# A decoder layer on one core: mask products moved to the end of the sample's score sums, query blocks spread over every eighth slot, and a row ring that grows at slots 60 and 92

## The chip, the cores and the metric

The kernel runs on one core of a Trainium2 chip. The metric is the device time of one execution in microseconds (us), lower is better. TensorE is called PE in the profile, VectorE DVE, ScalarE ACT, GpSimd POOL and SyncE SP.

## The reference, cut to what matters

One inference step of one decoder layer, for 256 prompt tokens and 32 sample tokens (8 sequences of 4 tokens, each with 1,024 cached keys). Two parts of it are touched by the change.

The sample's attention: an indexer picks the 256 best keys of each sample token, and the softmax runs over these keys alone. The kernel does this with a mask that is added to the logits (0 for a picked key, -1e30 for another).

```python
sel = top_k(index_score, 256)
logits = einsum('qngd,qsnd->qngs', q, k[sel]) * HEAD_DIM ** -0.5
p = softmax(logits)
o = einsum('qngs,qsnd->qngd', p, v[sel])
```

The expert layer (PEER): each token makes 8 queries, the product of two lists of keys gives each query its best 16 of 16,384 experts, and each expert is one row of a table `u` and one of a table `v`:

```python
q = (hb @ w_q).reshape(T, 8, 2, 128)
s = einsum('thpd,phkd->thpk', q, sub_keys)
e, g = the 16 best sums of one key of each half, their softmax
act = gelu(einsum('thkd,td->thk', u_tab[e], hb))
y = einsum('thk,thkd->td', g * act, v_tab[e])
```

## The kernel before, in words

Each engine has its own list of instructions, written out by hand in program order, and the engines meet at semaphores. The program has two stages: everything up to the expert layer's first expert (some 430 us), and a loop of 288 slots (the rest).

**The sample's score sums.** `sample_scores(G)` (line 737) is called for G = 0 and 1, four sequences each. It takes three PSUM banks of a ring (G = 0 from DVE's ring `V`, G = 1 from ACT's ring `A`). Its first products are the mask's: `rep_bf` times `mbS` (lines 743 and 745, bf16), which open the sums with `start=True`. Then come eight products of queries and cached keys (line 754) and one of the new keys (line 755), whose last one closes the sums. PE waits once for the mask, `mbS_ready`, ahead of both calls. DVE then takes the maxima (`sample_max`, lines 1599 to 1602) of G = 0 and G = 1, copies one held bank of the output convolution (line 1623), sums (`sample_sum`, line 1609) and copies turned probabilities (lines 1627 and 1630). ACT takes the exponentials (line 1222). PE transposes the probabilities (`turn_probs`, line 768) and multiplies them by the values (`sample_values`, line 784). The next stages on PE, the attention's output and the output projection (lines 819 and 831), wait for that.

**The loop of slots.** A slot is one expert of each of 128 tokens: slots 0 to 127 belong to the first 128 prompt tokens, 128 to 255 to the second, and 256 to 287 to the sample (four groups of tokens side by side). For each slot:

- POOL asks for 128 table rows with one indirect DMA (`ask`, line 1072): row `eidx` of `u` and `v` side by side, 2,048 float32 for each of 128 partitions, 1.05 MB. Below, this is called a row. It goes to buffer `home[i]` of a ring `pairs`.
- DVE multiplies the `u` half by the token and sums (`dot`, line 1842). ACT makes the weight and a diagonal matrix of it (`weigh`, lines 1276 to 1281). PE multiplies the diagonal by the `v` half into PSUM (lines 958 and 960), four instructions of 512 columns, and tells `v_used`.
- `ask(i)` waits for `v_used` of the slot that last had this buffer. The ring has 7 buffers at first, and it grows to 9 and to 11. The four new buffers lie where weights of the query projection lay, so the first request for each of them waits for another thing: buffers 7 and 8 for the end of query block 11, buffers 9 and 10 for the end of query block 15. POOL makes its requests strictly in order of slots.

The query projection is 16 blocks (`query_block(j)`, line 889, 16 instructions on PE, line 897). Blocks 2, 3, 0, 1 and 4 are done ahead of slot 0, in that order, and blocks 5 to 15 at every sixth slot from slot 4, ahead of that slot's own products. ACT copies each out of PSUM (line 1286). A unit of experts (one head of the first 128 tokens) needs two blocks: `score_unit` (line 861) makes its scores on PE and `route`, on DVE in 16 steps between the dots, picks its experts. `ROUTE_PLAN` says how many steps follow each dot, and `SCORED` the slot from which a unit's steps may begin. `LATE` is a list of slots with other small PE work: residual rows, the second gate, scores of the later tokens. At slot `H2_REST` PE turns the later tokens' inputs for DVE.

`keep_busy(A, 4)` (line 935) is four products of 288 columns that nothing reads, between the last block and slot 0.

Of the kernel before, what the change touches and what calls it, by code (L numbers as in the profile page):

```python
# [18 lines left out]
P = 128  # L19
D = 1024  # L20
DC = D // P
SEQ = 256
NB, NS = 8, 4
NSM = NB * NS
TOK = SEQ + NSM
PAST, PAGE = 1024, 128
# [12 lines left out]
NKEY = PAST + NSM  # L39
PH, PK, PTOP = 8, 128, 16  # L40
# [160 lines left out]
def layer_program(nc, key_rows, cache_v, index_rows, page_table, b_ada, peer_sub_keys, peer_uv, consts, weight_rows, front_rows,  # L201
# [3 lines left out]
    with ExitStack() as ctx:  # L205
# [6 lines left out]

        WSLOT = DC * 512
        NW = 2
        ALL_ROWS, RING = 11, ((0, 7), (50, 9), (74, 11))
        RESIDUAL = 278
        HEAD = PTOP
        ROUNDS = sum(SLOTS)
# [8 lines left out]
        rep_bf = sb("rep_bf", [NSM, 2 * P], BF16)  # L227
# [96 lines left out]
        mbS = part(NKEY // 2).bitcast(BF16)[0:NSM]  # L324
# [14 lines left out]
        kT = qkbuf[:, 0:TOK]  # L339
        kiT = qkbuf[:, TOK:2 * TOK]  # L340
        QIs = qkbuf[:, 2 * TOK:2 * TOK + 2 * NB * 32].rearrange("p (v q) -> p v q", v=2)
        Qs = qkbuf[:, 2 * TOK + 2 * NB * 32:2 * TOK + 3 * NB * 32]
# [14 lines left out]
        def small(n):  # L357
# [48 lines left out]
        mbS_ready, oT_ready, gates_ready, conv_in, a_ready, tail_ready, tail_row = (  # L406
            sem("mbS_ready"), sem("oT_ready"), sem("gates_ready"), sem("conv_in"), sem("a_ready"), sem("tail_ready"),
            sem("tail_row"))
# [41 lines left out]
        units = [(0, h, 1) for h in range(PH)] + [(t, h, 2) for t in range(1, 3) for h in range(0, SLOTS[t] // HEAD, 2)]  # L450
        first_slot = [sum(SLOTS[0:t]) + HEAD * h for t, h, _ in units]
        CONV_FILL = (7, 1)
        SUB_ORDER = (0, 2, 1, 3)
        BLOCKS_FIRST = (2, 3, 0, 1, 4)
        BLOCK_AT = {4 + 6 * n: 5 + n for n in range(11)}
        SCORE_AT = {5 + 12 * n: 2 + n for n in range(6)}
        LATE = list(range(67, 67 + 2 * 15, 2))
        H2_COPY, H2_REST = 60, 100
        ROUTE_STEPS = 16
        SCORED = [0, 0] + [j + 2 for j in SCORE_AT] + [LATE[k] + 2 for k in range(4, 9)]  # L460
        ROUTE_PLAN, ROUTED_AT = [], [0]
        left = ROUTE_STEPS
        for i in range(ROUNDS):
            n, unit = 0, len(ROUTED_AT)
            while unit < len(units) and i >= SCORED[unit] and n < (2 if unit < 4 else 1):
                n, left = n + 1, left - 1
                if not left:
                    ROUTED_AT.append(i)
                    unit, left = unit + 1, ROUTE_STEPS
            ROUTE_PLAN.append(n)  # L470
# [4 lines left out]
        for i in range(ROUNDS):  # L475
            n = [rows for first, rows in RING if first <= i][-1]
# [11 lines left out]
        logit_bank, sum_bank = {}, []  # L488
# [6 lines left out]
        def _(pe):  # L495
            A, V = Banks(bankA, a_full, a_free), Banks(bankD, d_full, d_free)

            pe.wait_ge(in_front, 16)
            def keep_busy(ring, n):

                if ring.n >= len(ring.banks):
                    pe.wait_ge(ring.free, ring.n - len(ring.banks) + 1)
                for _ in range(n):
                    pe.matmul(ring.banks[ring.n % len(ring.banks)][:, 0:TOK], ones[:, :], xT[:, 0, :], start=True, stop=True)
# [49 lines left out]
            for name in ("q", "kvw", "qi"):  # L554
# [7 lines left out]
                for k in range(DC):  # L562
                    q = k % 4
                    pe.wait_ge(h_ready, k + 1)
                    mm = pe.matmul(b[32 * q:32 * q + 32, 0:width], hT[:, k, SEQ:TOK], w[:, k, :], start=(k < 4), stop=(k >= 4),  # L565
                                   skip_group_check=True)
                A.close(mm)
                for t in range(2):
                    b = A.open(pe)
                    for k in range(DC):  # L570
                        mm = pe.matmul(b[:, 0:width], hT[:, k, COLS[t]:COLS[t] + P], w[:, k, :], start=(k == 0), stop=(k == DC - 1))  # L571
# [54 lines left out]
            for gg in range(2):  # L626
                mm = pe.matmul(b[:, NH * gg:NH * gg + NH], cv["rep"][0:NSM, gg * P:(gg + 1) * P], wis[0:NSM, 2, :],
                               start=True, stop=True)
# [5 lines left out]
            for G, ring in enumerate((V, A)):  # L634
                sbank = [ring.open(pe) for _ in range(3)]
                index_bank.append(sbank)
                for half in range(2):
                    for v in range(2):
                        for b4 in range(4):
                            bb = 4 * G + b4  # L640
# [4 lines left out]
                mm = pe.matmul(sbank[2][:, 0:NSM], QIs[:, 0, G * P:(G + 1) * P], kiT[:, SEQ:TOK], start=True, stop=True)  # L645
# [17 lines left out]
            for t in range(2):  # L663
# [6 lines left out]
                for hp in range(NH // 2):  # L670
                    b = A.open(pe)
                    for j in range(2):
                        mm = pe.matmul(b[:, j * W:(j + 1) * W], qiTz[:, 2 * hp + j, :], kiT[:, 0:W], start=True, stop=True)
# [3 lines left out]
                for hp in range(NH // 2):  # L677
                    b = V.open(pe)
                    logit_bank[t, hp] = b
                    for j in range(2):  # L680
                        pe.matmul(b[:, j * W:(j + 1) * W], qTz[:, 2 * hp + j, :], kT[:, 0:W], start=True, stop=False)
                        mm = pe.matmul(b[:, j * W:(j + 1) * W], ident_bf[:, :], mbP[:, 0:W], start=False, stop=True)
# [4 lines left out]
                for q in range(NH * per // 4):  # L687
                    b = A.open(pe)
                    for j in range(4):
                        mm = pe.transpose(b[:, j * P:(j + 1) * P], probs[:, (4 * q + j) * P:(4 * q + j + 1) * P], ident)  # L690
# [4 lines left out]
                for h in range(NH):  # L695
                    for c in range(per):
                        kv = zbuf[:, c, Z_V + (h // NG) * HD:Z_V + (h // NG + 1) * HD]
                        mm = pe.matmul(b[:, h * HD:(h + 1) * HD], probsT[:, (h * per + c) * P:(h * per + c + 1) * P], kv,  # L698
                                       start=(c == 0), stop=(c == per - 1))
# [6 lines left out]
                for gg in range(NG):  # L706
                    mm = pe.transpose(b[:, gg * P:(gg + 1) * P], orow[:, gg * P:(gg + 1) * P], ident)
# [14 lines left out]
            def conv_out(n):  # L722

                for j in [next(conv_blocks) for _ in range(n)]:
                    if j == 0:
                        pe.wait_ge(a_ready, 1)
                        slot[0] = weights(pe, g)
                    b = A.open(pe)
                    for k in range(4):
                        mm = pe.matmul(b[:, 0:TOK], slot[0][:, k, j * P:(j + 1) * P], aT[:, k, 0:TOK], start=(k == 0), stop=(k == 3))  # L730
                    A.close(mm)
                released[g] = (a_full, A.n)

            conv_out(CONV_FILL[0])

            pe.wait_ge(mbS_ready, 1)
            def sample_scores(G):

                ring = (V, A)[G]
                sbank = [ring.open(pe) for _ in range(3)]  # L740
                logit_bank[2, G] = sbank
                for half in range(2):
                    pe.matmul(sbank[half][:, :], rep_bf[:, G * P:(G + 1) * P], mbS[:, 512 * half:512 * half + 512], start=True,
                              stop=False, skip_group_check=True)
                pe.matmul(sbank[2][:, 0:NSM], rep_bf[:, G * P:(G + 1) * P], mbS[:, PAST:NKEY], start=True, stop=False,
                          skip_group_check=True)
                for half in range(2):
                    for b4 in range(4):
                        bb = 4 * G + b4
                        if half == 0:  # L750
                            pe.wait_ge(k_landed[bb], 16 * NPG)
                        at16 = sbank[half][32 * b4:32 * b4 + 32, :].rearrange("r (e g s) -> r e g s", e=4, g=NPG)
                        keys = keys_of(bb).rearrange("d (g e s) -> d e g s", g=NPG, e=NPG)[:, 4 * half:4 * half + 4]
                        pe.matmul(at16, Qs[:, bb * 32:(bb + 1) * 32], keys, start=False, stop=(b4 == 3), skip_group_check=True)
                mm = pe.matmul(sbank[2][:, 0:NSM], Qs[:, G * P:(G + 1) * P], kT[:, SEQ:TOK], start=False, stop=True,
                               skip_group_check=True)
                ring.close(mm, 3)
                scored.append((ring.full, ring.n))
# [32 lines left out]

            sample_scores(0)
            sample_scores(1)
            conv_out(CONV_FILL[1])
            conv_held.append((bankA[(A.n - 1) % 4], A.n))
            turn_probs(0)
# [5 lines left out]
            for G in range(2):  # L802
                mm = pe.transpose(b[:, G * P:(G + 1) * P], orowS[:, G * P:(G + 1) * P], ident)
# [4 lines left out]
            for c in range(CC):  # L808
                mm = pe.transpose(b[0:18, c * P:(c + 1) * P], tails[:, c, :], ident)
# [6 lines left out]
            for j in range(DC):  # L816
                b = V.open(pe)
                for k in range(4):
                    mm = pe.matmul(b[:, 0:TOK], w[:, k, j * P:(j + 1) * P], oT[:, k, 0:TOK], start=(k == 0), stop=(k == 3))  # L819
# [4 lines left out]
            for j in range(DC):  # L824
# [3 lines left out]
                for k in range(DC):  # L828
                    if j == 0:
                        pe.wait_ge(mix_ready, k + 1)  # L830
                    mm = pe.matmul(b[:, 0:TOK], w[:, k, (j % 4) * P:(j % 4 + 1) * P], mixT[:, k, :], start=(k == 0), stop=(k == DC - 1))  # L831
# [100 lines left out]
                        mm = pe.transpose(b[0:ROWS[t], q * P:(q + 1) * P], xT[:, 4 * half + q, COLS[t]:COLS[t] + ROWS[t]], ident)  # L932
                    A.close(mm)

            keep_busy(A, 4)
            for j, (t, s) in enumerate(slots):
                acc = bankD[2 * (t % 2):2 * (t % 2) + 2]
                if j in BLOCK_AT:
# [142 lines left out]
        def _(act):  # L1081
# [201 lines left out]
            def copy_query(j, a, e):  # L1283

                b = A.take(act)
                L.tell(act.activation(qpT[:, j, a:e], b[:, a:e], ACT.Copy), qp_ready)
                act.sem_inc(a_free, 1)
# [5 lines left out]
            L.tell(act.activation(std_row, b[:, 0:24], ACT.Copy), std_turned)  # L1293
            act.sem_inc(a_free, 1)
            L.tell(act.activation(nmax[:, 0:1], ident[:, 0:1], ACT.Exp))
            for j in BLOCKS_FIRST[:-1]:
                copy_query(j, P if j < 2 else 0, TOK)
                if j == 3:
                    copy_scores()
                    exps(0)  # L1300
                    L.tell(act.activation(nmax[:, 0:1], ident[:, 0:1], ACT.Gelu_apprx_tanh))
# [17 lines left out]
            for j in range(ROUNDS):  # L1319
                if j in EXP_AT:  # L1320
                    exps(EXP_AT[j])
                weigh(j)
                if j == 0:
                    copy_query(BLOCKS_FIRST[-1], 0, TOK)
                if j - 1 in BLOCK_AT:
                    copy_query(BLOCK_AT[j - 1], 0, TOK)
                if j - 1 in SCORE_AT:
                    copy_scores()
                if j - 1 in LATE:
                    late(LATE.index(j - 1))  # L1330

# [572 lines left out]
```

## Time and profile before

| what | value |
|---|---|
| median of 3 runs | 1167.31 us (1164.89 to 1168.9) |
| profiled execution, its own time | 1169.03 us |
| its span in the trace | 1167.2 us |
| mean granted clock of TensorE | 0.959 |
| PE busy | 967.7 us (83%) |
| DVE busy | 716.9 us (61%) |
| ACT busy | 416.1 us (36%) |
| POOL busy | 378.5 us (32%) |
| HBM read | 377.75 MB |

The span runs from the first to the last instruction; the execution's own time lies 1.8 us above it. Times of rows are counted from the span's start. A slice of the profile's page is a fortieth of the span, 29.2 us. PE's busy time counts a matmul until its modelled end, so a full PE is not one at its peak.

### The profile page before, as it was taken

How to read it: one execution, taken by the hardware profiler on the slowest of the kernel's cores; microseconds unless marked ns; L12 is line 12 of the kernel's file. 1: busy time of each engine (PE TensorE's matmuls, PEld its weight loads, DVE VectorE, ACT ScalarE, POOL GpSimd, SP SyncE). 2: the span in 40 equal slices, each digit the busy share in tenths (PEclk: the TensorE clock that was granted, in tenths of full speed). 3: DMA queues.
4: the chain of work that ended last, by engine and by line, in shares of the span. 5: the costliest groups of instructions: out<-in, count | busy, mean ns of one | idle time of the engine just before them, and what ended most of it. 6: DMA issues, size and time to landing. Idle time of an engine off the chain costs nothing.

```text
span 1167.2 us, 11138 instructions
## 1 busy us (share of the span) xinstructions
PE 967.7 (83%) x3288; PEld 490.0 (42%) x3288; DVE 716.9 (61%) x1782; ACT 416.1 (36%) x1120; POOL 378.5 (32%) x410
## 2 busy tenths in 40 slices
PE   5948998931999999999999987787787887777787
PEld 2413776721667785555444532232222222222222
DVE  1205688685705478766676678788884454444544
ACT  2101231300114135555455554434434433434343
POOL 0470105074020023334333433343333333333330
PEclk9967999875999999999999999989999999999999
DMA  9812314342664379999999999999999999999994
GB/s 372 349 55 105 126 73 186 111 160 80 259 273 182 144 304 386 420 421 421 421 421 421 421 422 421 422 422 421 421 422 421 422 422 421 422 421 421 422 421 170
DMA packets 52497, 380.06 MB, mean 326 GB/s; under 512 B 7139, under 2 KB 7315, under 8 KB 11094
## 3 DMA queue, kind: packets, MB, share of 16 engines
q0 software_dynamic: 46016, 312.90, 65.3%
q1 hardware_dynamic: 6134, 66.11, 14.4%
q8 instruction: 26, 0.43, 0.1%
q10 hardware_dynamic: 288, 0.35, 0.1%
q14 instruction: 33, 0.27, 0.1%
HBM read 377.75 MB, written 1.59 MB: 325 GB/s over the span
## 4 chain that ended last, share of the span: by engine, by line
PE 42%; DMA 41%; DVE 6%; another core or an unknown queue 4%; issue 4%; ACT 3%; POOL 0%; SPq 0%; DVEq 0%; ACTq 0%; POOLq 0%
DMA big<-peer_uv,oT 37%; PE twoA L593 7%; PE twoD L958 7%; PE twoD L960 6%; PE twoA L897 4%; PE twoA L571 3%; PE twoD L831 3%; DMA big<-weight_rows 3%; DVE big L1842 2%; PE twoA L565 2%; PE twoD L819 1%; DMA r<-peer_uv,oT 1%; PE twoA L513 1%; PE twoA L730 1%
## 5 line engine op out<-in xcount | busy, mean ns | idle before, releaser
L1072 POOL DMA_INDIRECT big<-peer_uv,oT x259 | 245.4, 948 | 482.9 <-PE twoD L960 370.2
L958 PE MATMUL twoD<-big 128*128 128x512 f32 x518 | 284.2, 631 | 99.5 <-ACT big L1281 98.9
L1842 DVE CUSTOM_DVE_ANT_0 big<-big,twoA 128x1024 f32<-128x1024 f32 x146 | 178.2, 1221 | 144.2 <-DMA big<-peer_uv,oT 142.3
L960 PE MATMUL twoD<-big 128*128 128x512 f32 x518 | 266.7, 597 | 0.0
L1276 ACT ACTIVATE oT<-oT,wsel 128x1 f32<-128x1 f32 x288 | 84.6, 294 | 319.4 <-DVE oT L1842 316.0
L958 PEld LDWEIGHTS twoD<-big 128*128 128x128 f32 x518 | 83.8, 189 | 270.7 <-ACT big L1281 235.5
L1842 DVE CUSTOM_DVE_ANT_0 big<-big,twoD 128x1024 f32<-128x1024 f32 x113 | 137.9, 1221 | 70.8 <-DMA big<-peer_uv,oT 68.4
L960 PEld LDWEIGHTS twoD<-big 128*128 128x128 f32 x518 | 99.2, 191 | 125.2 <-issue 125.2
L593 PE MATMUL twoA<-hT,big 128*128 128x288 f32 x448 | 117.2, 417 | 6.2 <-issue 6.1
L1281 ACT ACTIVATE big<-ctab,oT 128x128 f32<-128x128 f32 x288 | 115.7, 402 | 9.4
L593 PEld LDWEIGHTS twoA<-hT,big 128*128 128x128 f32 x448 | 85.1, 194 | 34.5 <-issue 12.3
L1278 ACT ACTIVATE oT<-oT,zall 128x1 f32<-128x1 f32 x288 | 84.9, 295 | 9.5
L1019 POOL DMA_INDIRECT r<-key_rows,key_at x40 | 37.9, 946 | 40.3 <-PE twoD L698 28.4
L897 PE MATMUL twoA<-hT,big 128*128 128x288 f32 (+1 forms) x192 | 45.6, 393 | 0.0
L1019 POOL DMA_INDIRECT big<-index_rows,index_at x32 | 30.3, 947 | 46.9 <-DVE index_at L1395 37.4
L523 PE MATMUL twoA<-ctab,r 128*128 128x9 f32 x80 | 10.8, 265 | 41.6 <-ACT r L1091 41.6
L1072 POOL DMA_INDIRECT r<-peer_uv,oT x29 | 27.4, 945 | 42.6 <-PE twoD L960 38.1
L897 PEld LDWEIGHTS twoA<-hT,big 128*128 128x128 f32 x192 | 35.3, 193 | 12.1 <-issue 4.4
L571 PE MATMUL twoA<-big,hT 128*128 128x512 f32 (+1 forms) x96 | 38.9, 565 | 0.0
L958 PE MATMUL twoD<-r,big 128*128 128x512 f32 x58 | 31.4, 624 | 9.0 <-ACT big L1281 8.9
L1437 DVE TENSOR_TENSOR r<-zall 128x640 f32<-128x640 f32 (+1 forms) x3 | 2.5, 822 | 58.2 <-ACTq L1124 58.1
L513 PE MATMUL twoA<-big,fronts 128*32 128x512 f32 x192 | 24.8, 637 | 14.1 <-DMA big<-weight_rows 14.1
(340 smaller groups left out, 1058.8 us busy)
## 6 DMA issues: line engine op xcount, KB each, us to landing
big<-weight_rows SPq DMA_DIRECT2D x24, 2048.0 KB
big<-weight_rows SPq DMA_DIRECT2D x8, 1024.0 KB, 4.7
big<-peer_uv,oT POOLq DMA_INDIRECT x259
r<-weight_rows SPq DMA_DIRECT2D x1, 2048.0 KB, 13.2
big<-weight_rows SPq DMA_DIRECT2D x1, 1312.0 KB
xT<-token_rows SPq DMA_DIRECT2D x1, 1152.0 KB, 7.8
out_y_prompt<-r SPq DMA_DIRECT2D x2, 512.0 KB
r<-key_rows,key_at POOLq DMA_INDIRECT x40
```

Source lines behind the costliest of these rows:

```text
L513: mm = pe.matmul(b[32 * q:32 * q + 32, :], cT[:, k, :], w[:, k, :], start=(k < 4), stop=(k >= 4), skip_group_check=True)
L571: mm = pe.matmul(b[:, 0:width], hT[:, k, COLS[t]:COLS[t] + P], w[:, k, :], start=(k == 0), stop=(k == DC - 1))
L593: mm = pe.matmul(b[:, 0:TOK], w[:, k, j * P:(j + 1) * P], hT[:, k, 0:TOK], start=(k == 0), stop=(k == DC - 1))
L897: mm = pe.matmul(b[:, begin:TOK], w[:, k, (j % 4) * P:(j % 4 + 1) * P], hT[:, k, begin:TOK], start=(k == 0), stop=(k == DC - 1))
L958: pe.matmul(acc[0][:, :], diag[j % NDG], row[:, 0:512], start=(s == 0), stop=(s == SLOTS[t] - 1), skip_group_check=True)
L960: mm = pe.matmul(acc[1][:, :], diag[j % NDG], row[:, 512:D], start=(s == 0), stop=(s == SLOTS[t] - 1), skip_group_check=True)
L1019: pool.indirect_dma_start(dst, None, src, bass.IndirectOffsetOnAxis(ap=at, axis=0)).then_inc(done, 16)
L1072: pool.indirect_dma_start(pairs[home[i]], None, peer_uv, bass.IndirectOffsetOnAxis(ap=eidx[:, t, s:s + 1], axis=0)).then_inc(row_in[home[i ...
L1276: L.tell(act.activation(w, w, ACT.Gelu_apprx_tanh, scale=token_scale[:, 8 * t:8 * t + 1]))
L1278: L.tell(act.activation(w, w, ACT.Copy, scale=gate[:, t, s:s + 1]))
L1281: act.activation(diag[j % NDG], ident, ACT.Copy, scale=w).then_inc(diag_ready, 1)
L1842: dve.tensor_tensor_reduce(out=row, in0=row, in1=h2tok[t][:, :], scale=1.0, scalar=0.0, op0=ALU.mult, op1=ALU.add, accum_out=dots[:, t, s: ...
```

## The change

Four things change.

1. `sample_scores(G)` begins with the key products, which now open the sums. The mask's products are in a function of their own, `sample_mask(G)`, which closes them. PE runs both calls of `sample_scores`, then waits for `mbS_ready`, and then runs both masks.
2. Query block 4 goes from its place ahead of slot 0 to slot 2, and the later ones lie at every eighth slot: block 4 + n at slot 2 + 8n. Block 11 so goes from slot 40 to 58, and block 15 from 64 to 90. The scores of units 2 to 7 go from slots 5, 17, ... 65 to 11, 27, ... 91. `keep_busy(A, 4)` ahead of slot 0 is gone.
3. The ring grows to 9 buffers at slot 60 (before: 50) and to 11 at slot 92 (before: 74).
4. What follows in the plan is later: `LATE` begins at slot 93 (before: 67), `H2_REST` is 123 (before: 100), and units 4 to 7 are routed with two steps after each dot (before: one).

```diff
-        ALL_ROWS, RING = 11, ((0, 7), (50, 9), (74, 11))
+        ALL_ROWS, RING = 11, ((0, 7), (60, 9), (92, 11))
...
-        BLOCKS_FIRST = (2, 3, 0, 1, 4)
-        BLOCK_AT = {4 + 6 * n: 5 + n for n in range(11)}
-        SCORE_AT = {5 + 12 * n: 2 + n for n in range(6)}
-        LATE = list(range(67, 67 + 2 * 15, 2))
-        H2_COPY, H2_REST = 60, 100
+        BLOCKS_FIRST = (2, 3, 0, 1)
+        BLOCK_AT = {2 + 8 * n: 4 + n for n in range(12)}
+        SCORE_AT = {11 + 16 * n: 2 + n for n in range(6)}
+        LATE = list(range(93, 93 + 2 * 15, 2))
+        H2_COPY, H2_REST = 60, 123
...
-            while unit < len(units) and i >= SCORED[unit] and n < (2 if unit < 4 else 1):
+            while unit < len(units) and i >= SCORED[unit] and n < (2 if unit < PH else 1):
...
-            pe.wait_ge(mbS_ready, 1)
             def sample_scores(G):
...
-                for half in range(2):
-                    pe.matmul(sbank[half][:, :], rep_bf[:, G * P:(G + 1) * P], mbS[:, 512 * half:512 * half + 512], start=True,
-                              stop=False, skip_group_check=True)
-                pe.matmul(sbank[2][:, 0:NSM], rep_bf[:, G * P:(G + 1) * P], mbS[:, PAST:NKEY], start=True, stop=False,
-                          skip_group_check=True)
...
-                        pe.matmul(at16, Qs[:, bb * 32:(bb + 1) * 32], keys, start=False, stop=(b4 == 3), skip_group_check=True)
-                mm = pe.matmul(sbank[2][:, 0:NSM], Qs[:, G * P:(G + 1) * P], kT[:, SEQ:TOK], start=False, stop=True,
+                        pe.matmul(at16, Qs[:, bb * 32:(bb + 1) * 32], keys, start=True, stop=False, skip_group_check=True)
+                pe.matmul(sbank[2][:, 0:NSM], Qs[:, G * P:(G + 1) * P], kT[:, SEQ:TOK], start=True, stop=False,
+                          skip_group_check=True)
+
+            def sample_mask(G):
+
+                ring, sbank = (V, A)[G], logit_bank[2, G]
+                for half in range(2):
+                    pe.matmul(sbank[half][:, :], rep_bf[:, G * P:(G + 1) * P], mbS[:, 512 * half:512 * half + 512], start=False,
+                              stop=True, skip_group_check=True)
+                mm = pe.matmul(sbank[2][:, 0:NSM], rep_bf[:, G * P:(G + 1) * P], mbS[:, PAST:NKEY], start=False, stop=True,
                                skip_group_check=True)
                 ring.close(mm, 3)
...
             sample_scores(0)
             sample_scores(1)
+            pe.wait_ge(mbS_ready, 1)
+            sample_mask(0)
+            sample_mask(1)
...
-            keep_busy(A, 4)
             for j, (t, s) in enumerate(slots):
```

ACT's list follows: its copy of block 4 is no longer after slot 0's weight.

## Rows read from the trace of the kernel before

**Rows 1.** The profile's page: the 40 slices, the clock granted and the DMA rate

```profile
PEclk9967999875999999999999999989999999999999
GB/s 372 349 55 105 126 73 186 111 160 80 259 273 182 144 304 386 420 421 421 421 421 421 421 422 421 422 422 421 421 422 421 422 422 421 422 421 421 422 421 170
```

**Rows 2.** Windows of the loop: busy time by engine, granted clock, DMA share, GB/s

```profile
580.00:600.00 20.00, 18.00 (x47) 9.24 (x46) 15.19 (x45) 11.11 (x28) 6.71 (x8) 0.91 1.01 420
800.00:900.00 100.00, 78.32 (x162) 27.69 (x161) 75.70 (x206) 44.61 (x124) 38.00 (x40) 1.00 1.01 421
```

**Rows 3.** The chain that ended last, at the score sums: start, us, what

```profile
345.87 0.53 PE twoD L743 x2
...
346.42 1.85 PE twoD L754 x16
```

**Rows 4.** DVE in order of time at the score sums: start, us, instruction, idle before

```profile
348.72 1.39 DVE L1599 TENSOR_REDUCE stat<-twoD 128x1 f32<-128x512 f32 x3 [27.66 <-PE twoD L755]
...
351.46 1.39 DVE L1599 TENSOR_REDUCE stat<-twoA 128x1 f32<-128x512 f32 x3 [0.97 <-PE twoA L755]
...
353.48 0.46 DVE L1623 COPY r<-twoA 128x288 f32<-128x288 f32 x1 [0.26 <-PE twoA L730]
```

**Rows 5.** ACT in order of time, the exponentials of G = 0 and G = 1

```profile
350.58 0.69 ACT L1222 ACTIVATE r<-twoD,nmax 128x512 f32<-128x512 f32 x1 [3.94 <-DVE nmax L1602]
...
353.32 0.69 ACT L1222 ACTIVATE big<-twoA,nmax 128x512 f32<-128x512 f32 x1 [0.74 <-DVE nmax L1602]
...
355.13 0.19 ACT L1222 ACTIVATION_READ_ACCUMULATOR big<-twoA,nmax 128x1 f32 x1
```

**Rows 6.** PE in order of time, turning G = 1's probabilities, the sample's values

```profile
355.53 1.06 PE L768 MATMUL twoA<-ctab,big 128*128 128x128 f32 x8 [0.62 <-ACTq L1225]
...
356.87 1.95 PE L784 MATMUL twoD<-big,r 128*32 128x128 f32 x64 [0.16 <-DVE r L1630]
```

**Rows 7.** PE around slot 0: blocks 0 and 1, block 4, keep_busy

```profile
429.63 4.51 PE L897 MATMUL twoA<-hT,big 128*128 128x160 f32 x32
433.98 4.04 PE L897 MATMUL twoA<-hT,r 128*128 128x288 f32 x16
437.86 2.10 PE L504 MATMUL twoA<-xT,ones 128*128 128x288 f32 x8
```

**Rows 8.** ACT, the diagonal of slot 0

```profile
435.26 0.40 ACT L1281 ACTIVATE big<-ctab,oT 128x128 f32<-128x128 f32 x1
```

**Rows 9.** POOL's requests for rows 0, 5, 7 and 17, idle before each

```profile
424.35 0.94 POOL L1072 DMA_INDIRECT big<-peer_uv,oT  x1 [86.99 <-issue]
...
434.42 0.94 POOL L1072 DMA_INDIRECT big<-peer_uv,oT  x1 [4.08 <-PE twoA L897]
...
441.95 0.94 POOL L1072 DMA_INDIRECT big<-peer_uv,oT  x1 [5.36 <-PE twoD L960]
...
468.08 0.94 POOL L1072 DMA_INDIRECT big<-peer_uv,oT  x1 [3.86 <-PE twoD L960]
```

**Rows 10.** DVE's dots of rows 0, 5, 6, 7, 13 and 17

```profile
431.33 1.22 DVE L1842 CUSTOM_DVE_ANT_0 big<-big,twoD 128x1024 f32<-128x1024 f32 x1 [0.27 <-issue]
...
443.01 1.22 DVE L1842 CUSTOM_DVE_ANT_0 big<-big,twoD 128x1024 f32<-128x1024 f32 x1 [0.40 <-DMA big<-peer_uv,oT]
445.48 1.22 DVE L1842 CUSTOM_DVE_ANT_0 big<-big,twoD 128x1024 f32<-128x1024 f32 x1 [0.34 <-DMA big<-peer_uv,oT]
450.30 1.22 DVE L1842 CUSTOM_DVE_ANT_0 big<-big,twoD 128x1024 f32<-128x1024 f32 x1 [2.25 <-DMA big<-peer_uv,oT]
...
465.71 1.22 DVE L1842 CUSTOM_DVE_ANT_0 big<-big,twoD 128x1024 f32<-128x1024 f32 x1 [0.39 <-DMA big<-peer_uv,oT]
...
475.63 1.22 DVE L1842 CUSTOM_DVE_ANT_0 big<-big,twoD 128x1024 f32<-128x1024 f32 x1 [1.08 <-DMA big<-peer_uv,oT]
```

**Rows 11.** The chain inside the loop, from a row's landing to the next request

```profile
846.15 1.22 DVE big L1842
...
848.53 1.12 PE twoD L958 x2
849.65 0.87 PE twoD L960 x2
...
850.78 22.70 DMA big<-peer_uv,oT
```

**Rows 12.** PE after its longest wait in the loop's first 60 slots

```profile
595.61 1.32 PE L958 MATMUL twoD<-big 128*128 128x512 f32 x2 [2.00 <-ACT big L1281]
596.73 1.91 PE L960 MATMUL twoD<-big 128*128 128x512 f32 x2
```

More of the change, by code:

```diff
@@ L1295, in _ @@
             L.tell(act.activation(nmax[:, 0:1], ident[:, 0:1], ACT.Exp))
-            for j in BLOCKS_FIRST[:-1]:
+            for j in BLOCKS_FIRST:
                 copy_query(j, P if j < 2 else 0, TOK)
@@ L1322, in _ @@
                 weigh(j)
-                if j == 0:
-                    copy_query(BLOCKS_FIRST[-1], 0, TOK)
                 if j - 1 in BLOCK_AT:
```

## The prediction, on record before the changed kernel ran

> **What bounds the kernel now.** I read the page's slices first. From the seventeenth slice (467 us) to the next to last the DMA rate is 420 to 422 GB/s without a dip [rows 1], and a window in the middle of the loop has PE at 78%, DVE at 76% and a DMA share of 1.01 [rows 2]. So the loop is bound by the rows' bytes: 1,048,576 bytes at 422 GB/s are 2.485 us a row. The dots say the same: rows 13 and 17 begin 9.92 us apart, 2.48 a row [rows 10]. Each moment in which no row is moving is lost for good, and a faster PE, DVE or ACT gives nothing while rows flow. Two other places can move the end: the stage ahead of the loop, where PE is the bound, and the loop's start (slices 15 and 16 show 304 and 386 GB/s [rows 1]). So I ask of each edit: does it shift the first request, and does a request come too late?
>
> **How late a request may be.** Row 17 was asked for at 468.08 and its dot began at 475.63, in the regular rhythm: a lead of 7.55 us leaves no gap [rows 9, 10]. Row 7 was asked for at 441.95, when little was in flight, and landed at 450.30, 4.82 after row 6 instead of 2.49 [rows 9, 10]. From row 6 (445.48) seven regular rows would put row 13 at 462.88; it came at 465.71. The late requests at the start cost 2.83 us.
>
> From a landing to the next request it is 4.63 us: dot at 846.15, products at 848.53, request at 850.78 [rows 11]. With T(i) as the start of dot i, slot i's products end at T(i) + 4.36 (849.65 + 0.87 less 846.15, rounded down).
>
> **Part 1, the mask last.** DVE had been idle for 27.66 us when the first sums arrived, so the mask, which DVE makes, was ready long before; PE was late, busy with the output convolution. The moved wait hides nothing and saves nothing. The order costs: the mask takes 0.55 us (345.87 to 346.42 [rows 3]), and a whole group 2.74 (DVE's two starts, 348.72 and 351.46 [rows 4]), so a group's keys take 2.19. Now G = 0's sums close at 345.87 + 2 x 2.19 + 0.55 = 350.80, some 2.2 later than before, and G = 1's at the same time as before. DVE takes about 1.79 for each group's maxima (353.48 less 0.26 idle less 351.46 = 1.76, plus handing on). It starts at 350.9 and is done at 354.45 instead of 353.22; its copy no longer waits 0.26, so DVE is 1.0 late. ACT takes 2.0 for a group's exponentials (353.32 to 355.32 [rows 5]); G = 0's now begin at 352.8 rather than 350.58 and G = 1's follow at 354.85 rather than 353.32, 1.53 late. PE's transposes of G = 1 wait for that (355.53 becomes 357.06 [rows 6]), end at about 358.2, and the values' products, at 356.87 before [rows 6], begin there. All behind them is a chain of PE work: **+1.35 us**. Bounds: 1.0 (DVE's lateness alone), 2.2 (G = 0's).
>
> **Part 2, the loop's start.** Block 4 (433.98 to 437.86) and keep_busy (to 439.80, less what the model adds) leave PE's way to slot 0 [rows 7]. Blocks 0 and 1 end at 434.1; slot 0's diagonal is there at 435.66 [rows 8]. Its products take 2.0, so row 7 is asked for at about 437.95 instead of 441.95 (request 0.27 after PE). Slot 1 ends at 439.4 (1.72 a slot back to back). Block 4 (3.88) is at slot 2, whose products end at 445.0, and row 9 is asked for at 445.3. Regular landings from row 5 (443.01) give row 9 at 452.95: a lead of 7.65, just the 7.55 that sufficed. I take the whole gap of before as regained: **-2.8 us** (bounds 0 and -2.8). The requests for rows 5 and 6 stay at 434.42: they wait for block 1, which doesn't move.
>
> **Part 3, the spacing.** A block every eight slots makes PE's work 8 x 1.72 + 3.88 + 0.45 / 2 = 17.9 us in 19.9 of rows (before 14.4 in 14.9 for six slots). PE is less pressed, but rows flowed at full rate before too: 0. With 7 buffers to slot 60, the tightest request follows a block: slot s ends at T(s-1) + 4.36 + 3.88 + 1.72 = T(s) + 7.47, so row s + 7 has a lead of 17.4 - 7.74 = 9.66 us, more than 7.55. The routing stays ahead of the requests: unit 4's steps end with slot 52 for a request that normally follows slot 55, unit 6's with 84 for row 96, unit 7's with 100 for row 112, asked after slot 101. Unit 8's end with slot 118 for row 128, asked after 117; DVE is ahead of PE by about 2.4 us, and eleven buffers forgive some ten more. The later LATE and H2_REST have five slots (12.4 us) before DVE needs them. All 0.
>
> **Part 4, the ring's growth.** This decides. Row 60 goes to buffer 7, which is free only when block 11 is done, and block 11 now stands at slot 58, after slot 57's products. Before, block 11 stood at slot 40, ten slots ahead of the growth. POOL asks in order, so rows 61, 62 and so on wait behind row 60, although old buffers are free. With T = T(57): products of slot 57 end at T + 4.36, block 11 at T + 8.24 (3.88 for the 16 instructions of rows 7), request at T + 8.51. Until then only rows 58 and 59 are in flight, the last of which lands at T + 4.97. In the regular rhythm row 60 lands at T + 7.46. What a row takes in an empty queue has two rows as witnesses. Row 0, asked for at 424.35 with more right behind it: row 5 landed at 443.01, which five regular rows earlier is 430.58, so the stream runs as if row 0 had landed 6.23 after its request. Row 7: row 13 at 465.71 less six rows is 450.79, 8.84 after the request, with late requests behind it. Row 60 is like row 0: seven requests can follow at once, 1.24 us apart. T + 8.51 + 6.23 - (T + 7.46) = 7.3 us lost; by row 7 it is 9.9. Row 0's dot itself began 6.98 after its request, which would give 8.0. The least that rows allow is POOL's instruction and the bytes alone, 0.94 + 2.49 = 3.43 after the request, 4.5 lost. I take 7.3, of the row that is nearest in kind; the ends are 4.5 and 9.9.
>
> The same happens at slot 92: buffer 9 waits for block 15, now at slot 90 (before: 64, with growth at 74). Again rows 90 and 91 alone are in flight. Two stalls: **+14.6 us** (9.0 to 19.8). Nothing gives it back, as the loop stays bound by rows.
>
> The Trainium skill's page "DMA: Bandwidth & Descriptors", section "Anatomy of one DMA — SWDGE (gpsimd) path", gives a fixed 2.0 us plus bytes at 436 GB/s, here an estimate of 4.4 us for a row. The trace shows 6.98 for the first row, so it disagrees. By the page each stall would be 8.51 + 4.4 - 7.46 = 5.5 us and the whole change +9.5 us.
>
> **Sum.** 1.35 - 2.8 + 14.6 = +13.15 on the profiled execution's 1169.03 (span 1167.2): 1182.2. That execution lies 1.7 above the median, so against 1167.31 I forecast **1180.5 us**.
>
> **Rivals.**
>
> *Slow restart.* Each stall costs 9.9 as row 7's does: 1.35 - 2.8 + 19.8 = +18.35, 1185.7. For it: the queue is empty. Against: row 7 had no burst behind it. 0.2.
>
> *Fast restart.* A row that finds everything idle lands sooner than row 0's stream says, say halfway to the least: 5.9 lost each, 1.35 - 2.8 + 11.8 = +10.35, 1177.7. For it: the stream's 6.23 is worked back from row 5, not seen. Against: row 0's dot at 6.98. 0.13. The Trainium skill's figure above would put it at 1176.8.
>
> *TensorE's clock.* With keep_busy gone PE idles 1.6 us ahead of slot 0. After a wait of 2.00 us two of a slot's products took 1.91 instead of 1.02 [rows 12], in a window whose granted clock is 0.91 [rows 2], so at times the lower of the two levels. Two slots at half rate are 3.4 us, row 9's request comes at 448.7 and the regained 2.8 us are gone: 1183.3. 0.14. After the stalls the same fall costs nothing, as nine or eleven buffers cover it. The skill's page "TensorE: Matmul & The Clock Gate", section "HAM oscillation — how this bites in real kernels", warns that waits for DMA between matmuls bring the low clock back; by it this rival would be the forecast. The trace bears it only in part: at 78% busy, with a wait in most slots, the clock stays at 1.00 [rows 2].
>
> *No stall, the other side.* If block 11 were done before row 60 must be asked for (T + 7.46 - 7.55, about T(57)), the growth is free. That needs a backlog of rows 58 to 62 in flight when block 11 ends, which only a PE that trails the landings by three rows or more would leave; part 3 has it caught up six slots after a block. Then 1.35 - 2.8 = -1.45, 1165.9, within 0.3% and not slower. 0.05.
>
> *One stall only*, the other being hidden: +5.85, 1173.2. 0.03.
>
> **Chances.** Forecast 0.45 (1179 to 1183), the rest as above. The range that leaves out the last two and little more at either end is 1176.5 to 1187. A measurement of this kernel can tell about 0.3%, 3.5 us, from no change. Slower by more than that 0.94, within it 0.04, faster 0.02.
>
> **What would show it.** In the profile of the changed kernel: two dips of the DMA rate at about 580 and 670 us, each worth 7 us at 422 GB/s; a wait of POOL of about 14 us (instead of 2.5 at most steps) ahead of rows 60 and 92, released by line 897; PE idle before slots 60 and 92; no dip between row 6 and row 7; row 13's dot 2.8 nearer to row 5's; the sample's values 1.35 later. I am wrong if the DMA rate holds 421 through both growths, or if the start loses what it gains.

## The result: 1.2% slower, by two gaps in the stream of rows

| what | before | after |
|---|---|---|
| median | 1167.85 us (8 runs) | 1182.3 us (7 runs) |
| ratio, 95% interval | | 1.0119 (1.0105 to 1.0133) |
| span of the profiled execution | 1167.2 us | 1181.2 us |
| mean granted clock of TensorE | 0.959 | 0.953 |

The forecast was 1180.5 us (1176.5 to 1187). The page of the changed kernel, against [rows 1]:

```profile
span 1181.2 us, 11112 instructions
...
PEclk9967999975999999999999999989999999999999
...
GB/s 374 341 54 113 113 72 186 134 138 101 277 221 180 143 321 422 422 421 421 307 421 421 305 423 421 421 422 421 421 421 421 422 421 422 421 422 421 422 422 217
```

The twentieth slice has 307 GB/s and the twenty-third 305, where all slices of the loop had 420 or more. The sixteenth has 422 instead of 386. Two windows of the changed kernel, with the columns of [rows 2], hold a gap each:

```profile
580.00:600.00 20.00, 15.09 (x41) 7.54 (x40) 8.46 (x24) 5.64 (x17) 9.50 (x11) 0.91 0.65 260
...
660.00:680.00 20.00, 16.00 (x46) 7.80 (x44) 7.54 (x14) 5.37 (x16) 5.05 (x6) 1.00 0.63 250
```

POOL's requests for rows 59, 60 and 61 and for 91, 92 and 93, as in [rows 9]. The bracket is the idle time ahead of each and what ended it:

```profile
570.94 0.94 POOL L1077 DMA_INDIRECT big<-peer_uv,oT  x1 [0.77 <-PE twoD L965]
585.66 0.94 POOL L1077 DMA_INDIRECT big<-peer_uv,oT  x1 [13.79 <-PE twoA L903]
586.90 0.94 POOL L1077 DMA_INDIRECT big<-peer_uv,oT  x1 [0.30 <-issue]
...
655.14 0.94 POOL L1077 DMA_INDIRECT big<-peer_uv,oT  x1 [4.66 <-PE twoD L965]
673.42 0.94 POOL L1077 DMA_INDIRECT big<-peer_uv,oT  x1 [17.35 <-PE twoA L903]
674.67 0.94 POOL L1077 DMA_INDIRECT big<-peer_uv,oT  x1 [0.30 <-issue]
```

Line 903 is the query block, so rows 60 and 92 wait 13.79 and 17.35 us for blocks 11 and 15. PE, at the first of them: block 11, and the first products after the gap. These two took 2.07 us where a regular pair takes 1.02 to 1.13, so at the lower of PE's two levels for a while. It held nothing back: the requests for rows 61 to 68 were 1.24 or 1.25 us apart, and row 62 came 2.07 after row 61.

```profile
581.35 4.04 PE L903 MATMUL twoA<-hT,big 128*128 128x288 f32 x16
...
593.63 2.07 PE L963 MATMUL twoD<-big 128*128 128x512 f32 x2 [4.36 <-ACT big L1286]
```

And the dots, of rows 57 to 62 and of rows 91 to 93, against [rows 10]:

```profile
577.15 1.22 DVE L1845 CUSTOM_DVE_ANT_0 big<-big,twoD 128x1024 f32<-128x1024 f32 x1 [1.15 <-DMA big<-peer_uv,oT]
579.64 1.22 DVE L1845 CUSTOM_DVE_ANT_0 r<-r,twoD 128x1024 f32<-128x1024 f32 x1 [1.26 <-DMA r<-peer_uv,oT]
582.09 1.22 DVE L1845 CUSTOM_DVE_ANT_0 big<-big,twoD 128x1024 f32<-128x1024 f32 x1 [1.22 <-DMA big<-peer_uv,oT]
591.26 1.22 DVE L1845 CUSTOM_DVE_ANT_0 big<-big,twoD 128x1024 f32<-128x1024 f32 x1 [7.93 <-DMA big<-peer_uv,oT]
595.27 1.22 DVE L1845 CUSTOM_DVE_ANT_0 big<-big,twoD 128x1024 f32<-128x1024 f32 x1 [2.06 <-DMA big<-peer_uv,oT]
597.34 1.20 DVE L1845 CUSTOM_DVE_ANT_0 big<-big,twoD 128x1024 f32<-128x1024 f32 x1
...
669.86 1.22 DVE L1845 CUSTOM_DVE_ANT_0 big<-big,twoD 128x1024 f32<-128x1024 f32 x1 [1.26 <-DMA big<-peer_uv,oT]
678.95 1.22 DVE L1845 CUSTOM_DVE_ANT_0 big<-big,twoD 128x1024 f32<-128x1024 f32 x1 [7.86 <-DMA big<-peer_uv,oT]
682.32 1.22 DVE L1845 CUSTOM_DVE_ANT_0 big<-big,twoD 128x1024 f32<-128x1024 f32 x1 [2.14 <-DMA big<-peer_uv,oT]
```

Row 59 to row 60 is 9.17 us and row 60 to 61 is 4.01, in place of 2.49 each; row 61 to 62 gives 0.41 back. From row 57 to row 63 it is 22.63 us where the kernel before took 14.88: 7.75 lost. From row 89 to row 95 it is 22.38 against 14.91: 7.47.

The start of the loop in the changed kernel: POOL's request for row 7, then the dots of rows 5, 7 and 13.

```profile
441.20 0.94 POOL L1077 DMA_INDIRECT big<-peer_uv,oT  x1 [1.38 <-PE twoD L965]
```

```profile
446.84 1.22 DVE L1845 CUSTOM_DVE_ANT_0 big<-big,twoD 128x1024 f32<-128x1024 f32 x1 [0.40 <-DMA big<-peer_uv,oT]
...
451.83 1.22 DVE L1845 CUSTOM_DVE_ANT_0 big<-big,twoD 128x1024 f32<-128x1024 f32 x1
...
466.74 1.22 DVE L1845 CUSTOM_DVE_ANT_0 big<-big,twoD 128x1024 f32<-128x1024 f32 x1 [1.25 <-DMA big<-peer_uv,oT]
```

Row 5 to row 13 is 19.90 us, eight times 2.49, where it was 22.70 [rows 10]. In this execution the gap behind row 6 is gone. In the nine executions with this start, this one included, the same stretch took 19.90 to 21.39 us, so 19.90 is the best case.

The sample's score sums: the chain of the changed kernel at the first key product, the first mask, G = 0's values and the attention's output, and the window with the values.

```profile
346.23 1.85 PE twoD L748 x16
...
350.61 0.53 PE twoD L756 x2
...
359.11 2.94 PE twoD L787 x64
...
366.95 15.65 PE twoD L825 x64
```

```profile
357.00:364.00 7.00, 6.62 (x143) 5.65 (x145) 1.37 (x5) 5.60 (x7) 0.00 (x0) 0.76 0.01 4
```

Before, the attention's output began here:

```profile
363.73 15.65 PE twoD L819 x64
```

The mask was ready in time in either order. Before, DVE's last write of it was this one, 31 us ahead of the first score product:

```profile
314.44 0.16 DVE L1590 TENSOR_SCALAR r<-big 32x32 bf16<-32x32 f32 x1
```

From the stage's first product to the attention's output it was 17.86 us (345.87 [rows 3] to 363.73), and now it is 20.72. The values' 64 products took 2.94 us rather than about 1.9, the eight transposes ahead of them 1.52 rather than 1.06, and the granted clock of the window is 0.76: for part of the stretch PE had the lower of its two levels, 1.2 GHz. Ahead of it PE had been idle for pieces of 0.21, 0.94 and 1.08 us. The Trainium skill's page "TensorE: Matmul & The Clock Gate", section "HAM oscillation — how this bites in real kernels", describes falls of the clock behind waits for DMA between bursts of products. The trace agrees in part: the clock fell, but behind shorter waits, for ACT and DVE, and the same idle pieces didn't bring a fall in four of the six profiled executions that have them (see part 1 below). What decides is not shown.

### The profile page after: what moved, and what is told of

It reads as the page before. It is cut to its first block, busy times and chain, and to the rows that moved or that the text cites. A ratio compares the mean times of both kernels' runs of the same rounds, so it can differ in the third digit from the quotient of the medians.

```text
span 1181.2 us, 11112 instructions
## 1 busy us (share of the span) xinstructions
PE 973.9 (82%) x3280; PEld 489.8 (41%) x3280; DVE 718.3 (61%) x1782; ACT 416.6 (35%) x1120; POOL 377.4 (32%) x410
## 4 chain that ended last, share of the span: by engine, by line
DMA 40%; PE 37%; DVE 7%; issue 6%; ACT 4%; another core or an unknown queue 4%; POOL 0%; SPq 0%; DVEq 0%; ACTq 0%; POOLq 0%
DMA big<-peer_uv,oT 36%; PE twoA L593 7%; PE twoD L963 5%; PE twoD L965 4%; PE twoA L903 3%; PE twoA L571 3%; DVE big L1845 3%; PE twoD L837 3%; DMA big<-weight_rows 3%; DMA r<-peer_uv,oT 2%; PE twoA L565 2%; PE twoD L825 1%; PE twoA L513 1%; PE twoA L730 1%
## 6 DMA issues: line engine op xcount, KB each, us to landing
r<-weight_rows SPq DMA_DIRECT2D x1, 2048.0 KB, 12.3
```

## Experiments

Ratios are to the kernel before, run on the same chip, with 95% intervals. Chips differ (the kernel before took 1161.3 to 1168.3 us), so the ratios are compared. Stretches and rows come from one profiled execution of each run. "The loop" is the time from row 0's request to row 287's dot. "Rows 57 to 63" is the time between these dots, 14.9 us when regular.

**Growth ten slots after the block.**

```diff
-        ALL_ROWS, RING = 11, ((0, 7), (60, 9), (92, 11))
+        ALL_ROWS, RING = 11, ((0, 7), (68, 9), (100, 11))
```

> The changed kernel with the ring growing at slots 68 and 100 instead of 60 and 92, so ten slots after blocks 11 and 15. Theory (late first requests for the new buffers): both DMA gaps vanish, the dots of rows 57 to 63 keep 2.49 us a row, and the time falls by 13.6 to 15.2 us, to about 1168. Rival (the smaller ring and the later plan are what costs, seven buffers for longer than before): the time stays at 1182 or rises, since seven and nine buffers now last eight slots longer.

Measured: 1.0004 (0.9987 to 1.0022). Rows 57 to 63 took 15.15 us and rows 89 to 95 14.89. The time falls back to that of the kernel before although the ring stays small for eight slots longer. The loop took 730.70 us, against 730.50 with the ring grown at 50 and 74 (the run without `keep_busy` below): the smaller ring costs nothing that shows.

**Blocks six slots earlier, growth where the change put it.**

```diff
+        BLOCK_AT = {{58: 52, 90: 84}.get(slot, slot): at for slot, at in BLOCK_AT.items()}
```

> The changed kernel with blocks 11 and 15 six slots earlier (at slots 52 and 84), the ring still growing at 60 and 92. Theory (the end of these blocks is what rows 60 and 92 wait for): both gaps go, the time is 12 to 14 us below the changed kernel's, a ratio to the kernel before of about 1.000 to 1.002. Rival (growth at these slots costs by itself, through POOL, DVE's copy at slot 60 or the new buffers): the gaps stay, ratio 1.012.

Measured: 1.0007 (0.9996 to 1.0018), rows 57 to 63 in 15.62 us, rows 89 to 95 in 14.90. POOL's requests for rows 59 and 60 of this kernel:

```profile
569.09 0.94 POOL L1078 DMA_INDIRECT big<-peer_uv,oT  x1 [4.65 <-PE twoD L966]
570.33 0.94 POOL L1078 DMA_INDIRECT big<-peer_uv,oT  x1 [0.30 <-issue]
```

Row 60 is now asked for 1.1 us before the dot of row 57 (571.43) instead of 8.51 after it. Row 59, with a lead of 7.29 us, still came in the regular rhythm. With the run above this settles what is waited for: it is the end of the block, and neither the growth nor its slot costs.

**The changed kernel once more, on that chip** (no edit).

> The changed kernel once more, as the neighbour of the run above on one chip. Theory: ratio 1.012 as before, two gaps of 7.5 us at rows 60 and 92, and 19.1 us from the first score product to the attention's output where TensorE's clock doesn't fall (17.9 before the change), as in the three runs that share this code. Rival (the 20.7 us and the low clock belong to this kernel): 20.7 us again, granted clock below 1.00 in that stretch.

Measured: 1.0136 (1.0106 to 1.0166); rows 57 to 63 in 23.44 us, rows 89 to 95 in 22.39. The sample's stage, in this execution's chain:

```profile
340.48 1.85 PE twoD L748 x16
...
352.80 1.88 PE twoD L787 x64
...
359.59 2.56 PE twoD L825 x10
```

19.11 us from first product to attention's output, the values in 1.88: no fall of the clock. The 20.7 us belong to single executions, not to the kernel. The median, 1176.19 us, is 14.2 above the run with the earlier blocks on the same chip (1161.96): that is the price of the two gaps in time, where part 4 of the forecast said 14.6.

**Only the first growth late.**

```diff
-        ALL_ROWS, RING = 11, ((0, 7), (60, 9), (92, 11))
+        ALL_ROWS, RING = 11, ((0, 7), (68, 9), (92, 11))
```

> The changed kernel with the first growth at slot 68 and the second at 92 still. Theory (two separate gaps, each lost for good): one gap of 6.3 to 7.5 us remains, time 1174.5 to 1175.5. Rival (gaps share a cause or hide in each other): near 1182 or near 1168.

Measured: 1.0065 (1.0049 to 1.0081), 1175.22 us. Rows 57 to 63 in 15.27 us, rows 89 to 95 in 22.43. The loop took 738.22 us, 7.52 more than with both growths late. The two gaps are separate and alike, and the one that is left isn't given back.

**Growth four slots after the block.**

```diff
-        ALL_ROWS, RING = 11, ((0, 7), (60, 9), (92, 11))
+        ALL_ROWS, RING = 11, ((0, 7), (62, 9), (94, 11))
```

> The changed kernel with the ring growing at slots 62 and 94, four slots after blocks 11 and 15. Theory (a stall is the request's fixed lateness less 2.485 us for each slot of distance: 7.3 to 7.7 at two slots' distance): 2.4 to 2.8 lost each, so the time is 9.7 to 10 us below the changed kernel's, about 1172.5. Rival (the growth itself costs a fixed time, whatever the distance): unchanged at 1182.

Measured: 1.0034 (1.0009 to 1.0059), 0.0085 below the changed kernel: 9.9 us. Its POOL idles 9.56 us ahead of row 62:

```profile
577.06 0.94 POOL L1077 DMA_INDIRECT big<-peer_uv,oT  x1 [9.56 <-PE twoA L903]
```

The request is still 8.51 after row 57's dot (568.55), but rows 60 and 61 are in flight by then. Rows 57 to 63 took 17.15 and rows 89 to 95 17.14 us: 2.25 lost each. That is a little less than the 2.4 to 2.8 expected: two slots of distance were worth 5.5 of 7.75, a little more than 2 x 2.485. By this a growth five slots after the block would be free on this spacing. That is an estimate (2.25 is less than one row's 2.485); no run has this distance, and the next that was run, eight slots, had no gap.

**The kernel before, with growth two slots after its blocks.**

```diff
-        ALL_ROWS, RING = 11, ((0, 7), (50, 9), (74, 11))
+        ALL_ROWS, RING = 11, ((0, 7), (42, 9), (66, 11))
```

> The kernel before with the ring growing at slots 42 and 66, two slots after its blocks 11 (slot 40) and 15 (slot 64). Theory: two gaps of 7.5 to 10 us as in the changed kernel, time 1183 to 1187. Rival (the gaps come from the spacing of eight slots, which lets PE run dry): with six-slot spacing no gap, 1168.

Measured: 1.0162 (1.0113 to 1.021), 1178.75 us on a chip where the kernel before took 1161.44, so 18.8 us more by the ratio. Rows 39 to 45 took 23.07 us and rows 63 to 69 24.14: 8.2 and 9.2 lost. The wait ahead of row 42 was released by the block as well:

```profile
533.06 0.94 POOL L1072 DMA_INDIRECT big<-peer_uv,oT  x1 [11.53 <-PE twoA L897]
```

The gap therefore doesn't need the new spacing. The gaps are larger here because the requests came later: row 42's 9.00 after row 39's dot (524.06), row 66's 10.11 after row 63's, rather than 8.51. At the first PE ran without a pause and trailed the landings. At the second it did not: it idled 2.00 us for ACT ahead of slot 63's products.

**The mask first again.** The changed kernel with `sample_scores` as it was before the change (mask, keys, new keys) and no `sample_mask` (only the lines behind the two calls are shown; the mask's products and the wait for them are back in their old place):

```diff
-            pe.wait_ge(mbS_ready, 1)
-            sample_mask(0)
-            sample_mask(1)
```

> The changed kernel with the mask's products first again, as before the change; all else as changed. Theory (the order across the two groups costs, with a spell of the low clock behind it): the first request comes 2.9 us sooner, the values' 64 products of G = 0 take 1.95 instead of 3.01 us, and the time falls by 2.9 us to about 1179.4. Rival (the order costs nothing and the later first request has another cause): first request and time unchanged.

Measured: 1.0094 (1.0062 to 1.0126) against the changed kernel's 1.0119; the intervals overlap, so the time alone doesn't decide. The trace does: 17.86 us from first product to attention's output, to the hundredth what it was before, and 1.25 less than the 19.11 of the changed kernel without a fall of the clock. So of the 2.9 us expected, 1.25 belong to the order; the rest was the clock's fall in one execution.

**The mask last in each group.**

```diff
             sample_scores(0)
-            sample_scores(1)
             pe.wait_ge(mbS_ready, 1)
             sample_mask(0)
+            sample_scores(1)
             sample_mask(1)
```

> The changed kernel with the mask's products last within each group: scores and mask of G = 0, then scores and mask of G = 1. Theory (what costs is that G = 0's sums close behind G = 1's keys, not that the mask is last): G = 0 closes as before the change, the first request comes 2.9 us sooner and the time falls by 2.9 us to 1179.4, as with the mask first. Rival (a mask at the end of a sum is itself slower, or its wait costs): unchanged at 1182.

Measured: 1.0102 (1.0087 to 1.0118). Its chain:

```profile
346.10 1.85 PE twoD L748 x16
...
348.29 0.53 PE twoD L756 x2
...
364.07 2.08 PE twoD L825 x8
```

17.97 us, 0.11 more than with the mask first. Again 2.9 us had been expected, clock's fall included. A mask at the end of a sum costs 0.11 us; the other 1.14 of the 1.25 are G = 0's sums closing behind G = 1's keys.

**Without the products that nothing reads, in the kernel before.**

```diff
-            keep_busy(A, 4)
```

> The kernel before without the four products that nothing reads ahead of slot 0; block 4 stays ahead of slot 0. Theory (they hold back the first requests that wait for used buffers by 1.9 us): row 7 is asked for 1.9 us sooner, most of the gap behind row 6 goes, the time falls by 1.9 to 2.4 us to 1165.5. Rival (they keep TensorE's clock up): the granted clock falls ahead of slot 0 and the time stays or rises.

Measured: 0.9988 (0.9978 to 0.9998), 1166.85 against 1168.32 us. Row 7 was asked for at 438.41, 15.67 us after row 0, where it was 17.60 before: 1.93 sooner. The loop took 730.50 us, where that of the kernel before took 733.03. The window around slot 0:

```profile
425.00:445.00 20.00, 19.50 (x84) 13.44 (x83) 18.10 (x64) 9.33 (x26) 8.43 (x9) 1.00 1.00 410
```

The clock stays at 1.00 without them. The time moved the way expected, by 1.4 us of the 1.9 to 2.4, and its interval all but touches no change.

**The parts that gain, together.** The mask first, the changed blocks and start, growth at slots 68 and 100.

> The mask first as before the change, the new query blocks and the start of the loop as changed, the ring growing at slots 68 and 100. Theory (parts add up): the start's 2.8 us are gained, nothing is lost: 1164 to 1165, 2.8 to 3.5 us below the kernel before. Rival (the start's gain is given back in the loop): 1168, no difference.

Measured: 0.9988 (0.9978 to 0.9998), 1166.71 us, some 1.4 us below the kernel before by the ratio, where 2.8 to 3.5 had been expected. The loop took 730.51 us, just as in the run above. So moving block 4, spacing the blocks and growing the ring later, together, add nothing to what leaving out `keep_busy` gives. This version and the run above are the fastest, and level.

## Why the prediction was right

The ledger of the prediction beside what the runs show, in us:

| step | forecast | measured |
|---|---|---|
| part 1, order of the sums | +1.35 | +1.25 (19.11 less 17.86) |
| a fall of the clock behind it | not foreseen | +1.6 in the profiled execution |
| part 2, the loop's start | -2.8 | -2.0 to -2.5 over the loop; row 5 to row 13: -1.3 to -2.8 |
| part 3, spacing and later plan | 0 | 0 (730.51 against 730.50) |
| part 4, two stalls | +14.6 | +15.2 by the dots, 13.0 to 15.4 over the loop, 14.2 in time |
| sum | +13.15 | ratio 1.0119: +13.9 (12.3 to 15.5) |

**Part 1** held step by step: the groups' keys 2.19 each, DVE's start at 351.27 with the stage 0.36 later than before, and G = 1's exponentials that hold the transposes. What I had not seen is that PE's clock can fall there. It fell in two of the six profiled executions that run both groups' keys ahead of the masks, in none of the other six; where it falls the stage takes 20.72 instead of 19.11. Two of six is too few to give a rate, or to show that the longer waits are the cause.

**Part 2** held in its mechanism: row 7's request came 13.62 us after row 0's (before 17.60) and the gap behind row 6 closed. The -2.8 was the most that could be regained, and three of the nine executions with this start show all of it between rows 5 and 13 (19.90 or 19.91 us). In the others a row among 7 to 14 came late even so, by up to 1.8 us, and the loops without a gap at the growths were 2.0 to 2.5 shorter than the one before. Of the two edits that free PE, leaving out `keep_busy` is enough; I had counted them together. The clock rival (0.14) did not come: PE idled 1.57 us ahead of slot 0 in the changed kernel, and its clock stayed at 1.00:

```profile
425.00:445.00 20.00, 17.93 (x84) 13.43 (x83) 18.41 (x77) 8.17 (x22) 8.51 (x9) 1.00 0.81 314
```

**Part 3** held: the loop took as long with the new spacing, the later plan and seven buffers to slot 68 as with the old ones, both without `keep_busy`. Rows 57 to 63 took 14.88 to 16.47 us in the seven executions without a late request there; what is over 14.9 are single rows that came late, of which more below.

**Part 4** carried the answer. The request was forecast 8.51 us after row 57's dot and came 585.66 - 577.15 = 8.51 after; the second 8.52. The one sum that was a choice, 6.23 us from a request into an empty queue to its landing, splits in two. Row 60 itself came 5.60 after its request, sooner than I took; row 61 came another 4.01 later. Counted back from row 63 (599.78) by three regular rows it is 6.67, and 6.41 for the second. So the stream's restart was mis-sized by 0.2 to 0.4, and row 0 was the better witness. Row 7 with 8.84 was none: rows 5 and 6 were still to land when it was asked for (dots at 443.01 and 445.48, request at 441.95), so its queue wasn't empty. That the size came out this close is in part luck. Counted the same way, row 0's stream gives 6.23 in the execution that I read and 5.69 to 6.94 in the others, and the nine gaps of this kind in five executions give 6.15 to 7.47.

One reading was wrong. I took row 0's dot, 6.98 us after its request, for the row's landing, and held it against a fast restart. But its bracket says 0.27 <-issue [rows 10], not DMA: DVE was busy picking experts until then. The delay is 6.97 or 6.98 in all twelve profiled executions, whatever the stream did. It entered neither the sum nor its bounds. The estimate of 4.4 us for a row by the Trainium skill's page "DMA: Bandwidth & Descriptors", section "Anatomy of one DMA — SWDGE (gpsimd) path", lies below the first row's 5.60. The trace agrees with it better if the count starts at the end of POOL's instruction (0.94 us): that leaves 4.66. For the stall it is too little either way, as the second row is late too, and the +9.5 worked out from it lies below the 12.3 to 15.5 measured. The rivals "no stall" and "one stall only" are excluded by the trace, and the latter by the run with only the first growth late as well. In "slow restart" each stall would be 9.9 and in "fast restart" 5.9; by the dots they were 7.75 and 7.47.

What stays open: over the whole loop the profiled execution took 743.74 us, 13.0 above the 730.70 of the run with late growth, whereas the second execution of the same kernel took 746.15, or 15.4 more. The two runs with another order of the mask and the same two gaps lie between, 13.3 and 13.8 above. So "nothing gives it back" holds only within some 2 us. Rows 83 and 127 came 3.4 us behind their predecessors in the second and 2.5 in the first. Such late rows, some 1 us or more behind, are not mere chance: rows 132, 144, 168, 188 and 247 are late in all nine executions with the new plan, rows 132, 140, 161, 180 and 242 in all three with the old one, and rows 83 and 127 in five of the nine. No run here tells what makes them late, nor why rows 83 and 127 are so in one execution and not in another.

## What to carry to other kernels

A loop bound by its transfers loses each moment in which none is in flight, and the way to such a moment is one request, held back in an ordered queue, that waits for work of the engine which itself waits for the data: here a 3.9 us block cost 7.5 us, because everything behind the request waited too, with buffers free. When a buffer is freed by a piece of work, that work must be done before its first request would normally be made; so the growth goes some slots behind the work (about five here, an estimate; eight and ten were free, four cost 2.25 us and two 7.5 or more), or the work goes earlier. And an order of products is judged by which consumer can start first, not by which operand comes last: a mask that was ready 31 us ago is no reason to close the first group behind the second.

## What was not expected of the hardware

The first row into an empty queue landed 5.60 and 5.53 us after its request, and the next one 4.01 and 3.37 us later, in place of 2.49, although the requests were 1.24 apart. In all eleven gaps with two slots of distance it was 5.36 to 5.94 for the first row and 3.02 to 4.53 for the second. What makes the second row late is not shown. TensorE's granted clock fell to 0.76 over seven us behind idle pieces of 0.21, 0.94 and 1.08 us in the changed kernel, and in other executions of the same instructions it did not.
